# Preparing a head's queries and keys one unit earlier on TensorE, in the prompt's latent attention

## The chip, the cores and the metric

One core of one Trainium2 chip. The metric is the device time of one execution in microseconds (us). The engines are named as in the profile: PE (TensorE matmul; PEld its weight loads), DVE (VectorE), ACT (ScalarE), POOL (GpSimd), SP (SyncE).

## The reference

One inference step of a two-layer decoder trunk: 512 prompt tokens and 8 sequences of 8 new tokens, model width 1024. Layer 0 mixes tokens by multi-head latent attention (16 heads), layer 1 by sliding-window attention; each is followed by a layer of small experts (8 heads with 16 experts each per token, whose rows are gathered from tables in HBM). All is 32-bit float. The part that the change touches is the prompt's latent attention, per head h:

```python
k_nope = jnp.einsum('bsl,lhn->bshn', ckv, w_uk)      # keys, 64 columns, from the 256 latent ones
v = jnp.einsum('bsl,lhd->bshd', ckv, w_uv)
s = (jnp.einsum('bqhn,bkhn->bhqk', qn, k_nope)
     + jnp.einsum('bqhr,bkr->bhqk', qp, kpe)) * MLA_SCALE   # kpe: 32 rotated columns, for all heads
s = jnp.where(k_pos[None, :] <= q_pos[:, None], s, NEG_INF)
p = jax.nn.softmax(s, axis=-1)
o = jnp.einsum('bhqk,bkhd->bqhd', p, v)
```

## The kernel before

The kernel is written with one instruction list per engine, and semaphores between them. Stages are blocks; the engines meet at a block's end. `mla_prompt` is one such block: it makes all values first, and then runs `attend` over 16 heads in 8 rounds of two heads. Nothing of the other stages runs beside it: the weights of the next ones are loaded in their own blocks.

A head is four units, one for each 128 queries; unit n of a head has n + 1 blocks of 128 keys. A round has eight units u: 0 to 3 are its first head (buffers qT0 and kT), 4 to 7 its second (qT1 and kT1). For each unit, in this order:

- PE makes the scores (L589), 128 queries by 128 to 512 keys, in one of three PSUM banks (2 to 4).
- DVE adds the causal mask to the last 128 keys (L636), takes the greatest of each row (L637) and makes the bias of the exponential (L640).
- ACT takes the exponential (L621) with row sums.
- PE turns the weights (L607), 128 by 128 at a time, into bank 5 or 6; DVE copies them to SBUF (L656).
- PE multiplies them with the values (L596) in bank 7; DVE divides by the row sum (L647, L648), which frees bank 7.

Before a head's units, its queries and keys have to be laid with the head's 96 columns on partitions. That takes three engines, each with a function in `mla_prompt`: `pool_prep` copies the head's queries and its part of w_uk into small tiles (L679, L680) as soon as the previous head's preparation on PE is done; `pe_prep` turns the queries into bank 0 (four transposes, L686) and makes the keys in bank 1 (four matmuls, L688); `act_prep` copies both to SBUF (L693, L694). There is one set of these two banks, and two sets of the SBUF tiles, one for each head of a round. PE waits for ACT's copies of a head (`ready`) ahead of that head's first scores, those of unit 0 or 4.

The order within an engine is fixed by its list. PE's list for step u is: scores of unit u + 2, turn the weights of unit u, values of unit u - 1, and then `amid(u)`. ACT's is: exponential of unit u, then `amid(u)`. DVE's is: bias of unit u + 2, copy of the turned weights of unit u, output of unit u - 1. POOL's list has nothing but `amid(u)`. `amid` is where the preparations stand: before the change, on all three engines, the second head's in step 1 and the next round's first head's in step 5. The first head of all is prepared ahead of the loop, and the last round prepares none for a next one.

Of the kernel before, what the change touches and what calls it, by code (L numbers as in the profile page):

```python
# [530 lines left out]
def attend(nc, sbuf, sem, bank, s, tag, rounds, units, scale, prep, v_of, out_of, sink_of=None):  # L531
# [5 lines left out]
    U = len(units)  # L537
# [18 lines left out]
    def all_rounds(eng, name, body):  # L556

        if sets == 1:
            with eng.Fori(0, rounds) as i:
                prep[name](eng, i, 0)  # L560
                body(i, lambda u: None)
            return

        def run(i, last):
            def amid(u):
                if u == 1:
                    prep[name](eng, 2 * i + 1, 1)
                if u == U // 2 + 1 and not last:
                    prep[name](eng, 2 * i + 2, 0)
            body(i, amid)  # L570
        prep[name](eng, 0, 0)
        with eng.Fori(0, rounds - 1) as i:
            run(i, False)
        run(rounds - 1, True)
# [1829 lines left out]
```

## Time and profile before

| what | value |
|---|---|
| runs of the kernel (3) | median 4434.69 us, 4431.17 to 4437.53 |
| profiled execution | 4426.35 us, span 4424.6 us |
| mean granted TensorE clock | 0.91 |
| busy share of the span | PE 83%, PEld 41%, DVE 56%, ACT 23%, POOL 54% |
| the stage of the change | 374.9 to 569.2 us from the span's start |

Times in the rows are us from the span's start. A timeline row gives start, duration, engine, line, operation, what is written and read, shapes and a count; in brackets stands how long the engine was idle before it, and what it waited for. The granted clock is a share of 2.4 GHz.

### The profile page before, as it was taken

The numbers are of one execution on the slowest core, as the hardware profiler recorded it, in microseconds if no ns is written. First come the engines' busy times: TensorE is split into PE (matmuls) and PEld (weight loads), VectorE is DVE, ScalarE is ACT, GpSimd is POOL, SyncE is SP. The second block draws the span as 40 slices with busy tenths as digits, with TensorE's granted clock in tenths as the row PEclk, the third lists the DMA queues.
The fourth block names the chain that finished last, engine by engine and source line by source line (L and its number), as shares of the span: only waits on it lengthen the run. The fifth ranks groups of instructions, "written<-read, shape, count | busy, mean of one in ns | idle before, by whom it ended". The sixth has DMA issues, their size and how long they took to land. (4 is left out here: it accounts for less than half of the span.)

```text
span 4424.6 us, 40708 instructions
## 1 busy us (share of the span) xinstructions
PE 3677.5 (83%) x11481; PEld 1828.7 (41%) x11481; DVE 2496.6 (56%) x6053; ACT 1035.7 (23%) x2641; POOL 2399.8 (54%) x2380
## 2 busy tenths in 40 slices
PE   2378779599999999989998989978777788877876
PEld 0144445245444454544464444634332234443321
DVE  1123526756566646754568556667767445594553
ACT  0012211134333334332311232112111112111111
POOL 0010000277777777775555656556577656557774
PEclk8688989799999999999998999999888888988888
DMA  9600012499999999999899989999999999989997
GB/s 339 249 0 7 0 63 59 147 396 380 386 379 382 371 390 387 387 376 398 328 390 345 401 338 343 366 370 402 335 386 402 386 365 368 402 326 409 409 409 301
DMA packets 519767, 1424.46 MB, mean 322 GB/s; under 512 B 89010, under 2 KB 157171, under 8 KB 518900
## 3 DMA queue, kind: packets, MB, share of 16 engines
q0 software_dynamic: 331776, 1208.11, 70.7%
q1 hardware_dynamic: 187364, 213.60, 14.3%
q8 instruction: 87, 1.43, 0.1%
q14 instruction: 108, 0.88, 0.1%
q10 hardware_dynamic: 432, 0.44, 0.0%
HBM read 1416.51 MB, written 7.14 MB: 322 GB/s over the span
## 5 line engine op out<-in xcount | busy, mean ns | idle before, releaser
L2007 PE MATMUL bank<-px_rows,px_d 128*128 128x512 f32 (+1 forms) x2304 | 1294.0, 645 | 348.3 <-DMA px_rows<-in_peer_v,px_experts 272.8
L1377 POOL DMA_INDIRECT px_rows<-in_peer_v,px_experts x1152 | 1173.4, 1019 | 731.8 <-PE bank L2008 467.5
L1377 POOL DMA_INDIRECT px_rows<-in_peer_u,px_experts x1152 | 1190.3, 1033 | 619.1 <-issue 309.6
L1404 DVE SCALAR_TENSOR_TENSOR px_rows<-px_rows,bank 128x1024 f32<-128x1024 f32 x768 | 920.9, 1218 | 732.4 <-DMA px_rows<-in_peer_u,px_experts 705.1
L2008 PE MATMUL bank<-px_rows,px_d 128*128 128x512 f32 (+1 forms) x2304 | 1247.1, 624 | 0.0
L2007 PEld LDWEIGHTS bank<-px_rows,px_d 128*128 128x128 f32 (+1 forms) x2304 | 410.7, 197 | 793.4 <-issue 655.4
L2008 PEld LDWEIGHTS bank<-px_rows,px_d 128*128 128x128 f32 (+1 forms) x2304 | 451.5, 196 | 626.5 <-issue 626.5
L1404 DVE SCALAR_TENSOR_TENSOR px_rows<-px_rows,h 128x1024 f32<-128x1024 f32 x384 | 457.6, 1220 | 98.9 <-DMA px_rows<-in_peer_u,px_experts 97.6
L1741 ACT ACTIVATE px_d<-ident,px_coef 128x128 f32<-128x128 f32 x1024 | 353.0, 394 | 558.1 <-DVE px_coef L1415 537.5
L1504 DVE TENSOR_REDUCE px_ntop<-bank 128x1 f32<-128x512 f32 (+1 forms) x72 | 46.0, 638 | 273.5 <-PE bank L2030 273.1
L2196 PE MATMUL bank<-px_room 128*128 128x256 f32 (+1 forms) x1024 | 178.9, 328 | 0.0
L2196 PEld LDWEIGHTS bank<-px_room 128*128 128x128 f32 x1024 | 155.5, 192 | 23.4 <-issue 11.8
L1733 ACT ACTIVATE px_gelus<-px_dots 128x8 f32<-128x8 f32 x144 | 30.0, 208 | 456.8 <-DVE px_rows L1404 456.1
L267 PE MATMUL bank<-mr_w,cT 128*9 128x512 f32 x384 | 55.8, 745 | 95.1 <-DMA mr_w<-in_w_mod 95.1
L2039 PE MATMUL bank<-px_room 128*128 128x256 f32 x512 | 121.2, 379 | 0.0
L1025 PE MATMUL bank<-pk_hT,pk_w 128*128 128x512 f32 x256 | 115.3, 605 | 0.0
L2060 PE MATMUL bank<-px_room 128*128 128x512 f32 x240 | 113.7, 596 | 0.6 <-ACT px_room L1805 0.6
L2039 PEld LDWEIGHTS bank<-px_room 128*128 128x128 f32 x512 | 97.1, 190 | 41.1 <-issue 31.2
L2019 PE MATMUL bank<-ident,px_room 128*128 128x128 f32 x512 | 89.7, 277 | 24.4 <-DMA px_room<-in_cache_mla_kpe 24.4
L417 POOL MEMSET rstd<- 128x4 f32 x1 | 0.1, 101 | 192.8 <-POOLq L301 192.8
L679 POOL COPY at_qs<-q 128x384 f32 (+1 forms) x16 | 8.1, 507 | 170.7 <-PE bank L688 170.6
L1779 ACT COPY px_room<-bank 128x512 f32<-128x512 f32 (+1 forms) x72 | 39.5, 549 | 250.4 <-PE bank L2047 221.7
(349 smaller groups left out, 3823.1 us busy)
## 6 DMA issues: line engine op xcount, KB each, us to landing
mr_w<-in_w_mod SPq DMA_DIRECT2D x24, 2048.0 KB, 20.0
px_room<-in_cache_mla_ckv SPq DMA_DIRECT2D x256, 128.0 KB, 5.3
px_room<-in_peer_w_q SPq DMA_DIRECT2D x64, 512.0 KB, 8.5
px_rows<-in_peer_u,px_experts POOLq DMA_INDIRECT x1152, 8.5
px_rows<-in_peer_v,px_experts POOLq DMA_INDIRECT x1152, 9.0
px_room<-in_swa_w_qkv SPq DMA_DIRECT2D x36, 512.0 KB, 9.3
px_room<-in_swa_w_o SPq DMA_DIRECT2D x24, 512.0 KB, 8.2
pk_w<-in_peer_w_q SPq DMA_DIRECT2D x16, 512.0 KB, 3.9
```

The costliest lines, as they stand in the source:

```text
L267: last = pe.matmul(bank[STRIPS * (r % 2) + j][strip(j), :], cT[:, c, :], w[r % 2][j][:, c, :], start=(c == 0), stop=(c == DC - 1))
L1025: last = pe.matmul(wide[:, 0:F], w[p][:, c, :], hT[:, c, 0:F], start=(c == 0), stop=(c == DC - 1))
L1377: pool.indirect_dma_start(row_buf[n % RING][:], None, table, offset(ap=experts[:, at:at + 1], axis=0)).then_inc(landed[n % RING], 16)
L1404: nc.vector.scalar_tensor_tensor(out=u[:], in0=u[:], scalar=1.0, in1=h, op0=ALU.mult, op1=ALU.mult, accum_out=dots[:, slot % KEEP:slot % K ...
L1504: kd.step(nc.vector.tensor_reduce(ntop[:, b % 2, g:g + 1], src, AX_X, ALU.max, negate=True))
L1741: nc.scalar.activation(diag[slot % RD][:, 0:shape.shape[1]], shape[:], ACT.Copy, scale=coef[:, slot % KEEP:slot % KEEP + 1]).then_inc(S_d, 1)
L2007: pe.matmul(bank[0][0:m, :], d[:, 0:m], v[:, 0:512], start=first, stop=last)
L2008: pe.matmul(bank[1][0:m, :], d[:, 0:m], v[:, 512:D], start=first, stop=last).then_inc(S_vf, 1)
L2019: pe.transpose(bank[2 + c][:, j * P:(j + 1) * P], page[:, j, c * P:(c + 1) * P], ident[:])
L2039: last = pe.matmul(bank[7][:, 0:KL], probsT[:, j * P:(j + 1) * P], page[:, j, 0:KL], start=(j == 0), stop=(j == GP - 1))
L2060: pe.matmul(out, lhs[:, 2 * g + c, :], w[:, c * 512:(c + 1) * 512], start=(g == 0 and c == 0), stop=False)
L2196: last = pe.matmul(bank[4 + hh // 2][:, hh % 2 * 2 * P:hh % 2 * 2 * P + n * P], w[:, c * 512 + hh * P:c * 512 + (hh + 1) * P], rows[:, 2 * ...
```

## The change

On PE alone `amid` does its preparations one step earlier: the second head's in step 0 instead of step 1, the next round's first head's in step 4 instead of step 5 (U is 8). In PE's list they then stand ahead of the scores of unit 3 (or 7), the turning of unit 1 (or 5) and the values of unit 0 (or 4), which they followed. ACT and POOL keep their places, and all instructions stay the same.

```diff
--- before.py
+++ after.py
@@ -562,10 +562,12 @@
             return
 
         def run(i, last):
+            ahead = 0 if name == "pe" else 1
+
             def amid(u):
-                if u == 1:
+                if u == ahead:
                     prep[name](eng, 2 * i + 1, 1)
-                if u == U // 2 + 1 and not last:
+                if u == U // 2 + ahead and not last:
                     prep[name](eng, 2 * i + 2, 0)
             body(i, amid)
         prep[name](eng, 0, 0)
```

## Rows read from the trace of the kernel before

**Rows 1.** Stretch: length, busy (count) of PE, PEld, DVE, ACT, POOL; clock, DMA, GB/s.
```profile
374.90:569.20 194.30, 153.31 (x736) 96.66 (x736) 108.97 (x384) 53.27 (x160) 11.14 (x30) 0.91 0.00 0
```

**Rows 2.** Waits of the attention stage: us in total, times, longest.
```profile
POOL at_qs L679 <- PE bank L688: 170.6, 15, 17.4
ACT at_qT L693 <- PE bank L688: 72.0, 16, 5.3
```

**Rows 3.** Timeline, second head, full clock: start, us, engine, line, idle before.
```profile
453.98 0.33 PE L607 MATMUL bank<-ident,at_probs 128*128 128x128 f32 x1 [0.92 <-ACT at_probs L621]
...
454.14 1.02 PE L589 MATMUL bank<-kT,at_qT 96*128 96x512 f32 x2
...
455.40 0.29 DVE L636 TENSOR_TENSOR bank<-bank,at_causal 128x128 f32<-128x128 f32 x1
...
456.00 0.60 PE L686 MATMUL bank<-ident,at_qs 128*96 128x128 f32 x4
...
456.53 1.93 PE L688 MATMUL bank<-ckvT,at_wks 128*64 128x512 f32 x4
...
457.17 0.28 DVE L648 TENSOR_SCALAR o_tok<-bank,at_inv 128x64 f32 x1 [0.16 <-DVE at_inv L647]
...
458.50 0.58 ACT L693 COPY at_qT<-bank 96x512 f32<-96x512 f32 x1 [3.58 <-PE bank L688]
...
459.70 0.46 PE L589 MATMUL bank<-at_kT,at_qT 96*128 96x128 f32 x2 [1.24 <-ACT at_kT L694]
...
460.20 0.30 DVE L636 TENSOR_TENSOR bank<-bank,at_causal 128x128 f32<-128x128 f32 x1 [2.75 <-PE bank L589]
```

**Rows 4.** Timeline, next round's first head, full clock.
```profile
463.64 0.28 DVE L648 TENSOR_SCALAR o_tok<-bank,at_inv 128x64 f32 x1
463.85 0.29 DVE L636 TENSOR_TENSOR bank<-bank,at_causal 128x128 f32<-128x128 f32 x1
...
464.94 1.08 PE L589 MATMUL bank<-at_kT,at_qT 96*128 96x512 f32 x2
...
466.06 0.30 DVE L636 TENSOR_TENSOR bank<-bank,at_causal 128x128 f32<-128x128 f32 x1 [0.32 <-PE bank L589]
...
470.43 0.55 PE L607 MATMUL bank<-ident,at_probs 128*128 128x128 f32 x3 [1.72 <-ACT at_probs L621]
...
471.78 0.28 DVE L648 TENSOR_SCALAR o_tok<-bank,at_inv 128x64 f32 x1
```

**Rows 5.** Timeline, last round, which prepares no further head.
```profile
561.46 0.30 DVE L636 TENSOR_TENSOR bank<-bank,at_causal 128x128 f32<-128x128 f32 x1 [0.32 <-PE bank L589]
...
564.58 0.28 DVE L648 TENSOR_SCALAR o_tok<-bank,at_inv 128x64 f32 x1
```

**Rows 6.** Line L688: count, ns at least, median and at most.
```profile
L688 PE MATMUL bank<-ckvT,at_wks x64: 592/592/689, 375.5 to 553.3; 128*64 128x512 f32 x64
```

**Rows 7.** Timeline, second head, half clock.
```profile
477.74 1.91 PE L589 MATMUL bank<-kT,at_qT 96*128 96x512 f32 x2
...
484.88 0.30 DVE L636 TENSOR_TENSOR bank<-bank,at_causal 128x128 f32<-128x128 f32 x1 [3.12 <-PE bank L589]
```

**Rows 8.** Stretches: two boundaries of rounds and a half-clock time.
```profile
445.57:451.53 5.96, 3.15 (x26) 2.83 (x26) 1.95 (x6) 2.29 (x6) 0.74 (x2) 1.00 0.00 0
468.70:474.66 5.96, 3.15 (x26) 2.83 (x25) 1.96 (x6) 2.29 (x6) 0.74 (x2) 0.98 0.00 0
474.44:481.27 6.83, 6.83 (x22) 4.37 (x22) 4.74 (x17) 1.02 (x4) 0.00 (x0) 0.50 0.00 0
```

**Rows 9.** Stretches: four rounds, from copy to copy.
```profile
385.12:409.47 24.35, 19.96 (x92) 12.92 (x92) 13.69 (x48) 6.63 (x20) 1.49 (x4) 0.86 0.00 1
409.47:435.37 25.90, 21.51 (x92) 14.01 (x92) 13.69 (x48) 6.63 (x21) 1.48 (x4) 0.80 0.00 0
435.37:458.50 23.13, 17.50 (x92) 10.80 (x92) 13.55 (x48) 6.63 (x21) 1.49 (x4) 1.00 0.00 0
458.50:483.18 24.68, 20.29 (x92) 12.86 (x92) 13.70 (x48) 6.63 (x21) 1.48 (x4) 0.86 0.00 0
```

## The prediction

> **What bounds the kernel now.** I first cut the span into stretches. The stage that the change touches, the prompt's latent attention, takes 194.30 us of 4424.6; the other 4230 us hold none of the touched work [rows 1]. Within it no engine is full: PE is busy 153.31 us, DVE 108.97, ACT 53.27, POOL 11.14, and DMA stands at 0.00. Nothing else runs beside it, and the next stage's first instruction stands behind the block's end at 569.2, so a microsecond saved here is one saved at the end. The waits show a stage of hand-overs: ACT waits 72.0 us in 16 pieces for the products that PE makes for the head copies, and POOL 170.6 us for the same products, before it lays out the next head's operands [rows 2]: POOL is always long done. ACT's wait isn't a gain by itself; I followed the chain that runs through it in the timeline.
>
> Below, unit u's steps are: scores (L589), bias on DVE (L636 to L640), exp on ACT (L621), turning the weights on PE (L607), DVE's copy of them (L656), values on PE (L596), output on DVE (L647, L648). "Preparation" is PE's four turns L686 and four products L688 for a head, "copies" are ACT's L693 and L694. A round is two heads, units 0 to 7.
>
> *Second head of a round, at full clock* [rows 3]. PE turns unit 0 at 453.98, makes scores of unit 3 from 454.14, turns unit 1, makes values of unit 0, and only then prepares, 456.00 to 458.46. ACT has stood still 3.58 us and copies from 458.50; scores of unit 4 start at 459.70 (PE idle 1.24), and DVE, which has waited 2.75 us, takes them at 460.20. From there to 465.45 the timeline has DVE without a gap, so DVE sets the pace of that stretch.
>
> *First head of the next round* [rows 4]. PE makes scores of unit 7 at 464.94, turns unit 5, makes values of unit 4, and prepares. Exp of unit 6 stands behind the copies on ACT; PE, done at 468.71, waits 1.72 us and turns unit 6 at 470.43; the output of unit 5 starts at 471.78. The last round has no such preparation, and there the way from unit 7's bias (561.46) to unit 5's output (564.58) is 3.12 us [rows 5], against 471.78 - 466.06 = 5.72 with it.
>
> **The change part by part.** No instruction is added or removed. Of 16 preparations, the first (ahead of the loop) stays; 8 for the second head and 7 for the next round's first head move, on PE alone, from the end of step 1 or 5 to the end of step 0 or 4. Each issues eight matmuls and no DMA; it is moved past one turning and one values product of its own engine, and now stands ahead of scores 3 or 7. SP's and POOL's queues are as before. PE's wait for POOL's copies (the first line of pe_prep) is reached earlier by one step, but POOL lays the operands out right after the previous preparation and then waits for the next one 11.4 us on average (170.6 / 15), so a step of 2 to 3 us earlier leaves it early. The two banks are free too, since scores 0 and 4 already waited for ACT's copies. I cost these at nothing; the cover is POOL's wait, and a POOL that came late would hold PE by as much. ACT keeps its order, with the copies between exp 1 and exp 2 (or 5 and 6).
>
> How long PE is held: a preparation lasts from 456.00 to 458.46, 2.46 us. One product's record is 592 ns [rows 6], and four take 1.93, so their starts are about 0.45 apart ((1.93 - 0.59) / 3) and the next matmul overlaps the last by 0.14: PE is held 2.32.
>
> *Second head, full clock.* Preparation starts where scores 3 started, 454.14, and the copies can start near 456.65 rather than 458.50, 1.85 earlier. That isn't the gain. Scores 3 are now late: 454.14 + 2.32 = 456.46, plus 1.02 of their own = 457.48. DVE's queue is in order, and behind bias 3 stand the copy of unit 1, the output of unit 0 and bias 4. From bias 3 (455.40) to the output of unit 0 (457.17) is 1.77, and bias follows 0.21 after an output's start (463.64 and 463.85 [rows 4]); DVE takes scores 0.04 after they end (464.94 + 1.08 to 466.06). So bias 4 comes at 457.48 + 0.04 + 1.77 + 0.21 = 459.50 instead of 460.20: **0.70 gained**, and DVE without a gap behind it carries that on. What is late next is scores 3, no longer scores 4, which are done by then (copies until about 457.7, scores 4 within 0.5 us). Were the copies all, it would be 1.85; were scores 3's delay never made up, a loss of 2.32. The rows on DVE's order decide between them.
>
> *Second head, half clock.* In four rounds PE's clock is halved at the start of a round, and the move then puts the preparation into it. In the round from 474 scores 3 start at 477.74 and take 1.91 [rows 7], full clock is back at 481.27 [rows 8]; of the 2.32 us of work 1.77 is done by then (half of 3.53), 0.55 is left: scores 3 at 481.82, bias 4 at 481.82 + 1.02 + 0.04 + 1.98 = 484.86 against 484.88 [rows 7]. **Nothing gained** in such a round.
>
> *First head of the next round.* It takes the place of scores 7: 464.94 + 2.32 + 1.08 + 0.04 = 468.38 for bias 7 (was 466.06). Preparation is done at 464.94 + 2.46 = 467.40 and exp 6 1.72 later, at 469.1, while bias 7, the copy of unit 5 and the output of unit 4 keep DVE until 470.4 (1.77 and 0.28, as in the second head). So the last round's way holds: 468.38 + 3.12 = 471.50 against 471.78: **0.28 gained**.
>
> Sum with the clock as in this execution: 4 x 0.70 + 4 x 0 + 7 x 0.28 = 2.80 + 1.96 = 4.8 us.
>
> *The clock.* Rounds, counted from copy to copy, last 23.13, 24.35, 25.90 and 24.68 us at granted clocks of 1.00, 0.86, 0.80 and 0.86 [rows 9]; one more round of 24.68 and two of 23.12 and 23.00 follow. So a fall to 1.2 GHz costs 1.23, 2.78, 1.56 and 1.56, together 7.1 us, 1.8 on average. A fall comes behind the stretch from the end of the second preparation to the next round's scores. That stretch is 5.96 us long with PE busy 3.15 us at both boundaries shown, yet only one of them is followed by a half clock [rows 8]: what PE did is the same, so it is where it lies in time that differs. In the changed kernel the heavy work ends with scores 7, at about 468.36, and the next scores come at about 474.38: 6.0 us, no shorter, with rounds about 1 us shorter. Nothing in the rows takes a fall away, and 7 boundaries have 4 now. I take 5: one more fall costs 1.8 and turns one gain of 0.70 to nothing: 4.8 - 2.5 = **2.3 us faster**.
>
> Here a rule of the Trainium skill speaks for more (TensorE: Matmul & The Clock Gate, "What's actually happening" and "HAM oscillation"): PE's clock is throttled by default, recent activity releases it, and idle gaps between bursts bring the throttle back. By that, the 1.72 us idle that goes could save the clock, and the sum would be the first rival's 14.7 us. The two like boundaries speak against it as the whole story.
>
> The profiled execution took 4426.35 us, its span 4424.6; the runs' median is 4434.69, 8.3 higher. I take the difference over to the median: 4434.69 - 2.3 = 4432.4.
>
> **The rivals.**
> *The falls go away.* The longest idle stretch of PE ahead of the falls (1.72) is broken up, and the clock stays at 2.4 GHz through the boundaries. Then 7.1 comes back and all eight second heads gain: 7.1 + 8 x 0.70 + 7 x 0.28 = 14.7, to 4420.0. For it: PE's work is spread more evenly. Against: the same idle at the boundary of 445.57 had no fall behind it.
> *Slower: a fall at every boundary.* Place: the seven boundaries. The changed round is shorter, and its light stretch may meet the chip's clock control at every turn; preparation then lies in half clock, too. Gains shrink to the first round's 0.70 and 7 x 0.28, together 2.7. At price p the falls cost 7p against 7.1 now: slower than before if p is over 1.4, at 1.56 by 1.1 us, and at the dearest seen, 2.78, by 19.5 - 7.1 - 2.7 = 9.7 us, to 4444.4. For it: more than half of the boundaries have it already. Against: no two neighbouring rounds after the first two have it now.
> *The move is worth nothing.* DVE's wait moves whole from scores 4 to scores 3 (and from unit 6 to unit 7), because preparation ahead of scores costs as much as it brings: 4434.7. For it: the wait does move. Against: 0.70 is left by the rows.
>
> **How the numbers follow.** A measurement of this kernel tells about 0.2%, 8.9 us, from no change. Chances: the forecast with four to six falls 0.57 (4429 to 4436); worth nothing, or seven cheap falls, 0.18 (4434 to 4436); falls gone, wholly or mostly, 0.14 (4420 to 4426); dear falls at every boundary 0.11 (4437 to 4444). Faster by over 0.2% needs the clock to hold and most terms to be a little larger: 0.15. Slower by over 0.2% needs the dear falls: 0.10. The rest, 0.75, is within. The range 4421 to 4441 reaches into both clock cases; beyond are their far ends.
>
> **What would show it.** In the changed profile: copies L693 start some 1.9 us earlier after their round's first turning than 458.50 - 453.98 = 4.52, so about 2.6, and DVE's wait for scores moves to unit 3, some 2.0 us, with bias 4 coming 5.5 us after the turning of unit 0 (6.22 now). Before unit 6's turning PE's idle of 1.72 is gone. A round at full clock lasts 22.1 us instead of 23.1. The number of rounds with a granted clock under 0.9 says which clock case holds. I am wrong if the stage is over 9 us shorter or longer than 194.3, or if full-clock rounds don't get shorter.

## The result, and the profile after

The changed kernel takes 4441.56 us, the median of 17 runs (4434.16 to 4448.83), against 4430.89 for the kernel before in the same number of runs (4424.89 to 4440.3): a ratio of 1.0022, with a 95% interval of 1.0015 to 1.0028. It is 10.7 us slower, where 2.3 us faster was forecast. The profiled execution has a span of 4439.2 us. Each kernel here has one profile, so all rounds and falls of the clock below are those of one execution; what the other executions did is seen in their times alone.

The attention stage holds that loss. This row of the changed kernel answers to [rows 1]: bounds and length of the stretch, busy us and instructions of PE, PEld, DVE, ACT and POOL, granted clock, DMA share and GB/s.

```profile
372.88:577.95 205.07, 174.55 (x736) 110.53 (x736) 109.11 (x384) 55.05 (x160) 11.14 (x30) 0.82 0.00 0
```

The stage lasts 205.07 us instead of 194.30 (10.8 more), PE is busy 174.55 instead of 153.31 with the same 736 matmuls, and the mean granted clock is 0.82 instead of 0.91. DVE and ACT have the same work. What follows the stage took 3861 us here and 3855 before; it ranges from 3847 to 3868 over all twelve profiles of this study, all of kernels that differ in the attention stage alone, so those 6 us can't be put down to the change.

The rounds, counted from one second head's copy to the next, answer to [rows 9]:

```profile
381.21:405.63 24.42, 20.72 (x93) 13.09 (x94) 13.61 (x48) 6.87 (x21) 1.49 (x4) 0.86 0.00 1
405.63:429.79 24.16, 20.48 (x93) 13.13 (x94) 13.61 (x48) 6.87 (x21) 1.49 (x4) 0.86 0.00 0
429.79:454.00 24.21, 20.52 (x93) 13.25 (x94) 13.62 (x48) 6.87 (x21) 1.49 (x4) 0.86 0.00 0
454.00:479.84 25.84, 22.16 (x93) 13.83 (x94) 13.61 (x48) 6.87 (x21) 1.48 (x4) 0.80 0.00 0
479.84:504.43 24.59, 20.90 (x93) 13.22 (x93) 13.61 (x48) 6.87 (x20) 1.49 (x4) 0.86 0.00 0
504.43:531.77 27.34, 23.94 (x93) 15.02 (x94) 13.70 (x48) 6.87 (x21) 1.49 (x4) 0.75 0.00 0
531.77:559.09 27.32, 23.92 (x93) 15.05 (x94) 13.70 (x48) 6.87 (x21) 1.49 (x4) 0.75 0.00 0
```

No round stands at a clock of 1.00; before, three of these seven did. Two rounds are at 0.75, with two falls in each. Two of the falls themselves, one at a round's end and one in the middle of a round, same columns:

```profile
397.29:404.12 6.83, 6.47 (x20) 4.55 (x21) 3.48 (x13) 1.02 (x4) 0.00 (x0) 0.50 0.00 0
509.93:516.76 6.83, 6.83 (x21) 4.02 (x21) 2.76 (x10) 0.56 (x2) 0.00 (x0) 0.50 0.00 0
```

In all, the stage has 74.9 us at half clock, where it had 33.3: each of the seven boundaries of rounds has its fall (four had one), and the last three rounds, of which the last isn't in the list, have another one in their middle. In both kernels a further fall stands at the very end of the stage (3.2 and 2.6 us of it inside). The falls start inside the light stretch ahead of the next round's scores: all seven in the changed kernel, and two of the four before (399.35 and 423.24; the row 474.44 of [rows 8] is one of the other two, which start at its end).

The steps themselves can be read in the first round, which is at full clock. The timeline of its second head answers to [rows 3] (start, duration, engine, line; in brackets the idle time before; lines are two higher than before):

```profile
378.55 0.33 PE L609 MATMUL bank<-ident,at_probs 128*128 128x128 f32 x1 [0.38 <-ACT at_probs L623]
...
378.71 0.60 PE L688 MATMUL bank<-ident,at_qs 128*96 128x128 f32 x4
...
381.10 1.12 PE L591 MATMUL bank<-kT,at_qT 96*128 96x512 f32 x2
381.21 0.58 ACT L695 COPY at_qT<-bank 96x512 f32<-96x512 f32 x1 [1.72 <-PE bank L690]
...
382.26 0.30 DVE L638 TENSOR_TENSOR bank<-bank,at_causal 128x128 f32<-128x128 f32 x1 [2.21 <-PE bank L591]
...
384.24 0.29 DVE L638 TENSOR_TENSOR bank<-bank,at_causal 128x128 f32<-128x128 f32 x1
```

Preparation follows the turning of unit 0 at once, the copies come 2.66 us after it (4.52 before), and DVE's long wait is now for scores 3 (2.21 us at 382.26), as forecast. Bias 4 comes 5.69 us after the turning of unit 0, where it came after 6.22.

The next round's first head, in the same round; below it the same three steps of the kernel before, in its first round, also at full clock:

```profile
388.07 1.08 PE L598 MATMUL bank<-at_v,at_probsT 128*128 x8 [0.29 <-issue]
...
391.38 1.13 PE L591 MATMUL bank<-at_kT,at_qT 96*128 96x512 f32 x2
...
392.54 0.30 DVE L638 TENSOR_TENSOR bank<-bank,at_causal 128x128 f32<-128x128 f32 x1 [2.76 <-PE bank L591]
...
393.17 0.55 PE L609 MATMUL bank<-ident,at_probs 128*128 128x128 f32 x3 [0.28 <-ACT at_probs L623]
...
395.68 0.28 DVE L650 TENSOR_SCALAR o_tok<-bank,at_inv 128x64 f32 x1
```

```profile
390.66 1.08 PE L596 MATMUL bank<-at_v,at_probsT 128*128 x8 [0.29 <-issue]
...
392.69 0.30 DVE L636 TENSOR_TENSOR bank<-bank,at_causal 128x128 f32<-128x128 f32 x1 [0.32 <-PE bank L589]
...
398.41 0.28 DVE L648 TENSOR_SCALAR o_tok<-bank,at_inv 128x64 f32 x1
```

From the values of unit 3 to the output of unit 5 it is 7.61 us (395.68 - 388.07) against 7.75 (398.41 - 390.66), and PE's idle time ahead of turning unit 6 is 0.28 instead of 1.72 us. So both halves of the change bring something at full clock, 0.53 and 0.14 us, and the loss is made elsewhere.

### The profile page after: what moved, and what is told of

Read it like the earlier page. It is cut to its first block and busy times, and to the rows that moved or that the text cites. A ratio compares the mean times of both kernels' runs of the same rounds, so it can differ in the third digit from the quotient of the medians.

```text
span 4439.2 us, 40708 instructions
## 1 busy us (share of the span) xinstructions
PE 3690.5 (83%) x11481; PEld 1841.5 (41%) x11481; DVE 2498.0 (56%) x6053; ACT 1038.0 (23%) x2641; POOL 2399.6 (54%) x2380
```

## The experiments

The theory ("clock"): the moved order is better at full clock, and the loss is made of more time at half clock. The rival ("order"): preparation ahead of scores 3 and 7 costs more than it brings, at any clock.

### 1. Spare products in the changed kernel, and in the kernel before

A spare product multiplies values with the identity into a score bank that is free, and nobody reads it: it does nothing but keep PE at work. `spare` is a slice of the values, handed to `attend` with its other arguments; that line is left out.

```diff
                 last.then_inc(S_ptps, 1)
+                if u >= 2:
+                    pe.matmul(score_bank(u)[:, 0:256], prep["ident"], prep["spare"][:, 0:256], start=True, stop=True)
                 if u:
                     values(u - 1)
```

The changed kernel with it:

> The changed kernel, with one spare product more on PE in each of steps 2 to 7 (256 columns into a score bank that is free, its result read by nobody; some 0.43 us at full clock). Theory 'clock': the loss is made of half-clock times in the attention stage (about 75 us of it in the changed kernel's profile, 33 before). With PE kept busier the falls go, rounds last 22.3 to 22.9 us, the stage is near 183 us instead of 194.3 before, and the time is 8 to 13 us under the kernel before. Rival 'order': the preparation ahead of scores 3 and 7 costs more than it brings at any clock; then the stage stays over 194 us, or is longer than that of the second kernel of this set.

Measured: 4418.46 us, ratio to the kernel before 0.9971 (0.9961 to 0.998). The stage and one round of it:

```profile
375.48:556.89 181.41, 157.73 (x832) 102.79 (x832) 108.48 (x384) 54.98 (x160) 11.15 (x30) 1.00 0.00 0
451.22:473.67 22.45, 19.68 (x105) 12.84 (x105) 13.57 (x48) 6.86 (x20) 1.49 (x4) 1.00 0.00 0
```

The clock is 1.00 through the stage, and rounds last 22.45 us, with 12 matmuls more in each on PE than in the changed kernel (96 in the stage). The stage is 12.9 us shorter than that of the kernel before, though the order is that of the slower kernel. "Order" falls. The medians differ by 15.1 us (4433.54 - 4418.46), more than the 8 to 13 expected; the stage's 12.9 are within it, and the rest isn't explained. The round is 0.67 us under the 23.12 of the kernel before, which is the 0.53 + 0.14 read above.

The kernel before with the same edit:

> The kernel before, with the same spare products in steps 2 to 7. Theory 'clock': the four falls go, every round lasts about 23.1 us, the stage is near 187 us, and the time 5 to 8 us under the kernel before; the changed order with the same spare products is 3 to 6 us faster than this. Rival 'order': this one is the faster of the two by 5 us or more.

Measured: 4438.12 us, ratio 1.0012 (1.0003 to 1.0021): slower, against the expectation. The stage, a round with a fall, and one of the five that follow without:

```profile
375.24:576.86 201.62, 164.17 (x832) 110.38 (x833) 111.28 (x384) 53.27 (x160) 11.14 (x31) 0.95 0.00 0
385.42:412.57 27.15, 23.44 (x104) 16.33 (x104) 14.10 (x48) 6.63 (x20) 1.49 (x4) 0.81 0.00 1
439.72:464.15 24.43, 19.47 (x104) 12.95 (x104) 13.86 (x48) 6.64 (x21) 1.49 (x4) 1.00 0.00 0
```

The clock did hold after two falls (20.5 us at half clock in all), but a round without one lasts 24.43, 1.30 more than without spare products. Where it is lost can be read in that round: the next round's first head's copies start 11.18 us after the second head's (450.90 and 439.72), against 10.24 in the kernel before (445.61 and 435.37), so 0.94 of the 1.30 arise ahead of them. From unit 4's scores on (440.92) the timeline has PE without a gap until the preparation is done, and the spare products of steps 2 to 5 stand ahead of that preparation, on which ACT and then PE wait in the order before. So this is no clean control, and its being slower than its twin says little about the order by itself; section 3 sets that right.

### 2. One half of the change at a time

Only the second head's preparation moved:

```diff
-                if u == U // 2 + ahead and not last:
+                if u == U // 2 + 1 and not last:
```

> Only the second head's preparation is moved (end of step 0 on PE); the next round's first head's stays at the end of step 5. Theory 'clock': a round at full clock is 0.5 us shorter than before (about 22.6), and the time goes by the number of falls N: before + 1.8 x (N - 4) - 0.5 per round without a fall, so between 4 us faster and 6 us slower, and the profile shows which N. Rival 'order': it is slower by about half of the whole loss, 5 us, also in rounds at full clock.

Measured: 4428.0 us, ratio 0.9984 (0.9974 to 0.9993): faster. The stage and three rounds:

```profile
376.43:566.75 190.32, 151.13 (x736) 94.20 (x736) 108.71 (x384) 54.26 (x160) 11.14 (x30) 0.93 0.00 0
407.40:432.18 24.78, 20.56 (x93) 12.59 (x94) 13.61 (x48) 6.76 (x21) 1.49 (x4) 0.86 0.00 0
432.18:454.78 22.60, 17.46 (x93) 10.93 (x94) 13.56 (x48) 6.76 (x21) 1.48 (x4) 1.00 0.00 0
454.78:480.40 25.62, 21.62 (x93) 13.78 (x93) 13.70 (x48) 6.75 (x20) 1.48 (x4) 0.80 0.00 0
```

A round without a fall lasts 22.60 us, 0.53 under the 23.13 of before, and falls stand at every other boundary, three in the seven rounds; the kernel before had four, at the first two and then at every other one. So part of the 4.0 us that this stage is shorter is one fall less, and not the order. The rounds with a fall last 24.78 and 25.62, against 24.68 and 25.90 before: in half-clock rounds the move brings little, as forecast.

Only the next round's first head's preparation moved:

```diff
-                if u == ahead:
+                if u == 1:
```

> Only the next round's first head's preparation is moved (end of step 4 on PE); the second head's stays at the end of step 1. Theory 'clock': a round at full clock is 0.1 to 0.3 us shorter than before (about 22.9), and the time again goes by the number of falls: before + 1.8 x (N - 4) - 1, between 5 us faster and 6 us slower. Rival 'order': slower by about half of the loss, 5 us, also at full clock.

Measured: 4440.18 us, ratio 1.0012 (1.0002 to 1.0023): slower. The stage and two rounds:

```profile
376.12:574.67 198.55, 164.77 (x736) 105.02 (x736) 109.50 (x384) 54.14 (x160) 11.14 (x30) 0.85 0.00 0
386.30:410.46 24.16, 20.28 (x92) 12.89 (x92) 13.71 (x48) 6.76 (x21) 1.49 (x4) 0.86 0.00 1
434.76:460.54 25.78, 21.92 (x92) 14.15 (x92) 13.71 (x48) 6.76 (x20) 1.49 (x4) 0.80 0.00 0
```

All seven rounds lie between 24.16 and 25.78, each with a fall; half clock takes 58.1 us of the stage. By the expectation's formula seven falls give 1.8 x 3 - 1 = 4.4 us slower, and the medians give 6.6. So it is this half that brings a fall to every boundary, and it has only 0.15 us a round to set against them (22.60 - 22.45). The falls in the middle of a round stand in neither half alone, only in both together.

### 3. Spare products in the light stretch alone, in both orders

```diff
+            def spare(u, n):
+                pe.matmul(score_bank(u)[:, 0:n], prep["ident"], prep["spare"][:, 0:n], start=True, stop=True)
...
                 amid(u)
+                if u == 5:
+                    spare(5, 512)
+            spare(6, 256)
             values(U - 1)
```

In the changed kernel:

> The changed kernel with two spare products in the light stretch alone: one of 512 columns behind step 5, one of 256 ahead of the last values of a round, both where PE stands idle. Theory 'clock': the fall behind this stretch goes at all boundaries; rounds 22.4 to 22.7 us, stage 181 to 184, 10 to 13 us under the kernel before. If a fall in the middle of a round comes by itself, and not only after one at the boundary, it stays and rounds of about 24 us are seen. Rival 'order': over 194 us.

Measured: 4419.61 us, ratio 0.9972 (0.9962 to 0.9982).

```profile
373.44:554.80 181.36, 152.56 (x768) 92.63 (x768) 108.41 (x384) 54.96 (x160) 11.15 (x30) 1.00 0.00 0
449.16:471.61 22.45, 19.02 (x97) 11.56 (x98) 13.55 (x48) 6.86 (x21) 1.49 (x4) 1.00 0.00 0
```

In the kernel before:

> The kernel before with the same two spare products in the same two places, so that they hold up nothing, as they did in the second kernel of the first set (rounds of 24.43 us at full clock). Theory 'clock': rounds of 23.1 us all through, stage 186 to 188, 5 to 8 us under the kernel before; the changed order with the same spare products is 4 to 6 us faster than this. Rival 'order': this one is the faster.

Measured: 4426.93 us, ratio 0.9985 (0.9974 to 0.9995).

```profile
376.09:562.73 186.64, 152.74 (x768) 90.80 (x769) 108.40 (x384) 53.27 (x160) 11.14 (x31) 1.00 0.00 0
455.80:478.93 23.13, 19.04 (x96) 11.32 (x96) 13.54 (x48) 6.63 (x21) 1.48 (x4) 1.00 0.00 0
```

Both are at 1.00 throughout, both with 32 more matmul instructions (two for each of 16 spare products), which hold up nothing: the full-clock round of the kernel before is 23.13, as without them, and that of the changed one 22.45, as with other spare products in section 1. This is the comparison of the two orders with the clock taken out: 22.45 against 23.13 a round, 181.36 against 186.64 us for the stage, 5.3 us for the changed order. The two medians differ by 7.3, to the same side, though the intervals of the two ratios overlap. The falls in the middle of a round went with those at its end, though nothing was added there.

With these stages the loss can be split: falls cost the kernel before 194.3 - 186.6 = 7.7 us and the changed one 205.07 - 181.36 = 23.7, and the order brings 5.3, so that 23.7 - 7.7 - 5.3 gives the stage's loss. That sum comes out by construction; what bears it out is that the seven rounds in the list above are together 20.7 us longer than seven of 22.45.

### 4. What held the end of a round

The next round's first head was the weak half of the change. Its place on PE matters little; but ACT's copies of it stand ahead of the exponentials of units 6 and 7. In the kernel before, unit 6's bias is done at 464.91 and unit 7's at 467.27, but ACT waits for PE's preparation and copies first:

```profile
468.74 0.58 ACT L693 COPY at_qT<-bank 96x512 f32<-96x512 f32 x1 [5.26 <-PE bank L688]
...
469.70 0.58 ACT L621 ACTIVATE at_probs<-bank,at_bias 128x384 f32<-128x384 f32 x1
```

In the next kernel the second head is moved as in the change, the next round's first head's preparation is back at the end of step 5 on PE, and ACT's copies of it stand at the end of step 7:

```diff
+            second = 0 if name == "pe" else 1
+            following = U - 1 if name == "act" else U // 2 + 1
+
             def amid(u):
-                if u == 1:
+                if u == second:
                     prep[name](eng, 2 * i + 1, 1)
-                if u == U // 2 + 1 and not last:
+                if u == following and not last:
```

> The half of the change that paid (second head on PE at the end of step 0), with PE's preparation of the next round's first head back at the end of step 5 and ACT's copies of it at the end of step 7 instead of 5, behind the exponentials of units 6 and 7. If those exponentials were what held the end of a round, the wait of 1.72 us before the turning of unit 6 goes and a full-clock round is 21.0 to 21.8 us (22.60 with the second head alone): 9 to 17 us under the kernel before, less 1.5 to 2.2 for each fall over four. If it is the order of scores 7 alone that mattered, rounds stay at 22.6 us.

Measured: 4416.39 us, ratio 0.9958 (0.9945 to 0.9972). The stage and two rounds:

```profile
375.68:554.40 178.72, 155.06 (x736) 96.28 (x737) 108.56 (x384) 55.75 (x160) 11.15 (x31) 0.90 0.00 0
405.43:428.39 22.96, 20.47 (x93) 12.86 (x93) 13.60 (x48) 6.97 (x20) 1.49 (x4) 0.85 0.00 0
428.39:449.79 21.40, 18.90 (x93) 11.67 (x94) 13.55 (x48) 6.97 (x21) 1.49 (x4) 0.92 0.00 0
```

All seven rounds have a fall, four of them a short one (3.4 us), so 21.40 is no full-clock round either, and the expected full-clock round wasn't seen in this run. With the spare products of part 3:

> The kernel of the line above with the two spare products behind step 5 and ahead of a round's last values. Full clock all through by the theory 'clock'; rounds of 21.0 to 22.0 us, stage 172 to 178, 16 to 22 us under the kernel before. If the spare products now stand in the way (PE has no idle time left there), rounds are up to 1.3 us longer than that.

Measured: 4412.28 us, ratio 0.9954 (0.994 to 0.9967).

```profile
375.18:551.40 176.22, 150.92 (x768) 92.39 (x768) 108.39 (x384) 55.76 (x160) 11.14 (x30) 1.00 0.00 0
405.27:426.99 21.72, 18.78 (x97) 11.53 (x97) 13.55 (x48) 6.97 (x20) 1.49 (x4) 1.00 0.00 0
```

Behind step 5 PE has no idle time left in this order, and 512 columns there are in the way. So the last version has them where the profile of the one without shows PE idle:

```diff
+                if u == 7:
+                    spare(6, 128)
                 if u:
                     values(u - 1)
                 amid(u)
+            spare(7, 384)
             values(U - 1)
```

> The kernel with late copies of the next round's first head, with spare products only where its profile shows PE idle at the end of a round: 128 columns ahead of the values of unit 6 (0.36 us idle there), 384 ahead of those of unit 7 (0.73 idle). Theory 'clock': no fall, and rounds of 21.4 us as at full clock without spare products (21.72 where 512 columns stood in PE's way behind step 5); stage 173 to 175, 17 to 21 us under the kernel before. If so little isn't enough, falls stay at some boundaries and rounds of 22.9 are among them.

Measured: 4411.68 us, ratio 0.9963 (0.9949 to 0.9977). The stage, a round, and PE at the end of preparation:

```profile
374.35:544.29 169.94, 147.22 (x768) 91.59 (x769) 108.40 (x384) 55.70 (x160) 11.14 (x31) 1.00 0.00 0
424.41:445.22 20.81, 18.32 (x97) 11.44 (x98) 13.55 (x48) 6.96 (x21) 1.49 (x4) 1.00 0.00 0
```

```profile
434.01 1.93 PE L697 MATMUL bank<-ckvT,at_wks 128*64 128x512 f32 x4
...
435.87 0.55 PE L613 MATMUL bank<-ident,at_probs 128*128 128x128 f32 x3
```

The round is 20.81 us, 0.6 shorter than expected: 21.40 had had a fall in it. Unit 6 is turned as soon as preparation ends, without the 1.72 us of [rows 4]. The stage is 24.4 us shorter than before; the medians show 15.7, and the interval of the ratio 10 to 23, so part of the stage's gain isn't seen in these five runs, and where it went isn't known. The profiled execution is the fastest of the five (4397.99; the others 4407.63 to 4414.96), so it may show more than the others gained. The interval overlaps that of the version ahead of it: which of the two is faster isn't shown; both beat the kernel before and the changed one.

The late copies alone, with both preparations on PE where they were:

> Late copies of the next round's first head alone, with both preparations on PE where they were before (ends of steps 1 and 5). If the two gains add, a full-clock round is 23.13 - (22.60 - 21.40) = 21.9 us, and with falls at half of the boundaries the time is 7 to 11 us under the kernel before.

Measured: 4420.37 us, ratio 0.9986 (0.9975 to 0.9996).

```profile
373.58:555.56 181.98, 152.37 (x736) 93.53 (x737) 108.83 (x384) 54.78 (x160) 11.14 (x31) 0.91 0.00 0
406.72:429.94 23.22, 20.21 (x92) 12.08 (x92) 13.65 (x48) 6.85 (x21) 1.49 (x4) 0.85 0.00 0
429.94:451.27 21.33, 17.43 (x92) 10.80 (x92) 13.55 (x48) 6.84 (x20) 1.49 (x4) 1.00 0.00 0
```

A full-clock round is 21.33 us, 1.8 under the kernel before. So the late copies bring 1.8 and the second head's place the other 0.5 (21.33 - 20.81). The expectation had 21.9, since it took the 21.40 for a full-clock round; 7.0 us between the medians is at the low end of its 7 to 11. Falls stand in four of its seven rounds.

## Why the prediction was wrong

- *The step that failed* is the number of falls: "Nothing in the rows takes a fall away, and 7 boundaries have 4 now. I take 5". There are seven at the boundaries, and three more in the middle of rounds, which no case had: ten in place of five. At 1.56 each, the forecast's price for the cheap case, seven would have given 1.1 us slower; it is 10.7. In the stage falls cost 23.7 us, where the forecast had 7.1 for four and 1.8 for one more.
- *The price of a fall* was about right. Against the full-clock round of its own order (22.45), a changed round with one usual fall is 1.71 to 2.14 longer, the round with the long one 3.4, and the two rounds with two 4.9. The forecast had 1.8 on average, up to 2.78, and 2.5 for an added fall with the 0.70 that is lost in such a round; measured, that lost part is 0.53. A fall in the middle, of which the forecast had none, adds some 3 us to its round (27.34 and 27.32 against 24.16 to 24.59).
- *The light stretch* was forecast rightly as no shorter (6.0 us; 6.06 in the changed order with the spare products of section 3), and read as if that left the falls nearly as they were. That doesn't follow: [rows 8] had shown like stretches with a fall and without one, so its length couldn't settle the count. The half with the next round's first head alone (a fall at each of seven boundaries, section 2) and a few products put into the stretch (none, section 3) show that the end of the round decides. What in it decides isn't shown.
- *The mechanism at full clock was right, its size too large.* The second head: 0.70 forecast, 0.53 measured (section 2). Scores 3 end 0.17 later than worked out (bias 3 comes 3.71 us after the turning of unit 0, not 3.54): PE is held 2.39 us instead of 2.32, and the scores take 1.12 instead of 1.02. The next round's first head: 0.28 forecast, 0.15 measured (22.60 - 22.45): bias 7 comes 2.44 later (4.47 us after the values of unit 3 start, against 2.03), not 2.32. Sum over a stage without falls: 8 x 0.70 + 7 x 0.28 = 7.6 by the forecast's terms, 5.3 measured.
- *The baseline.* The forecast started from a median of three runs, 4434.69; that of 17 is 4430.89. Its time of 4432.4 so stands for 4428.6 on the scale of the result, and the miss is 13.0 us, not the 9.2 between the two times. Its own sign of being wrong, a stage over 9 us longer, came true.
- *The rivals.* "A fall at every boundary" named the place and the sign, and with a chance of 0.11 it had up to 9.7 us slower, where 10.7 were measured. That the sizes are so near is in part luck: it had seven falls at the dearest price, and the kernel has ten, at several prices. "The falls go away" was wrong for this kernel, but is what the spare products make of it. The gap of 1.72 us went, PE's longest idle time inside the stage became 1.24 us, and time at half clock rose from 33.3 to 74.9 us. The rule of the Trainium skill that idle gaps bring the throttle back (TensorE: Matmul & The Clock Gate, "HAM oscillation") was no guide here; that section tells of a loop in which PE waits for DMA, and this stage has no such wait. "Worth nothing" falls with the rounds of 22.45 us.
- *What stays open*: why the second head's move alone keeps falls at every other boundary, the other half brings them to every one, and both together bring those in the middle. A lighter stretch, and another position of it in time, come to mind. No run varied the one without the other, but PE's busy time speaks against a stretch that is lighter as a whole. First the 7.12 us up to the changed kernel's first fall, and the same place of a round before, counted from the turning of unit 6, that has no fall behind it; then the 6.83 us ahead of a fall in the middle of a round. All are at full clock, in the columns of [rows 1]:

```profile
390.17:397.29 7.12, 5.19 (x26) 2.91 (x24) 3.53 (x12) 2.41 (x6) 0.74 (x2) 1.00 0.00 1
444.29:451.41 7.12, 4.31 (x27) 2.85 (x26) 2.49 (x9) 2.29 (x6) 0.74 (x2) 1.00 0.00 0
503.10:509.93 6.83, 5.71 (x30) 3.40 (x28) 3.93 (x14) 2.87 (x8) 0.74 (x2) 1.00 0.00 0
```

PE is busier ahead of both falls (5.19 and 5.71 us) than where none came (4.31, the kernel before). Only the last 4.12 us of the first stretch are lighter than their like (2.47 against 3.02). So the cause of the added falls is open beyond this: they come with the order of the round's end, and go with products added there.

## What to carry to other kernels

On PE, price a move of heavy products twice: by the order at full clock, and by the falls of the clock that it may bring, which PE's busy time didn't foretell here. Where a profile shows falls of the clock at some turns of a loop, a change of a microsecond can bring them to all of them; a spare product in idle time of PE is a cheap test, and here a cure (7.7 us of the stage in the kernel before, 23.7 in the changed one). And look at the engine that stands between: ACT's copies, queued ahead of two exponentials that were ready, were worth more than PE's order (1.8 us a full-clock round against 0.5 and 0.15).

## What the hardware showed that was not expected

- With the clock held at 1.00, more matmuls gave a shorter stage: 832 instead of 736, and 181.4 instead of 205.1 us.
- Falls can settle into a pattern of two for each round: the last rounds of the changed kernel, 27.34 and 27.32 us at a granted clock of 0.75, repeat to 0.02 us.
- Spare products cost nothing where PE stands idle (two a round, 23.13 us with and without), and six a round cost 1.30 us in a kernel where some stand ahead of products on which ACT waits (section 1).
- One fall (509.93) came behind 6.83 us at full clock in which PE was busy 5.71.
